# TensorE's loop over pairs of heads in the second block, written out

**Trace summary.** One profiled execution on the slowest core, in us unless ns is written; L12 is line 12 of the kernel. 1 busy time (PEld: TensorE's weight loads), 2 busy tenths in 40 slices (PEclk: granted clock), 3 DMA queues, 4 the chain that ended last, 5 costly groups with the idle time before them and its releaser, 6 DMA issues.

```text
span 2062.8 us, 30994 instructions
## 1 busy us (share of the span) xinstructions
PE 1986.6 (96%) x11858; PEld 1703.2 (83%) x11858; DVE 1058.8 (51%) x1616; ACT 736.9 (36%) x1158; POOL 62.1 (3%) x112
## 2 busy tenths in 40 slices
PE   6999988999999999999999999999998989999998
PEld 5777766888887888887899999989898879999886
DVE  4666665666425355552535554555555455444433
ACT  4333332333124233232335545555532243223322
POOL 2000000000002000000100000000000010000000
PEclk8999988999999999999999999999999999999999
DMA  5322212222233233223222222222222313333331
GB/s 157 73 62 69 61 41 62 72 71 65 88 114 97 86 92 90 86 89 113 82 82 75 70 83 63 82 63 72 63 62 64 110 41 112 92 92 92 92 110 53
DMA packets 244005, 167.30 MB, mean 81 GB/s; under 512 B 5294, under 2 KB 231702, under 8 KB 243911
## 3 DMA queue, kind: packets, MB, share of 16 engines
q1 hardware_dynamic: 242224, 160.98, 27.5%
q10 hardware_dynamic: 1286, 4.23, 0.6%
q0 software_dynamic: 400, 0.72, 0.1%
HBM read 163.81 MB, written 2.10 MB: 80 GB/s over the span
## 4 chain that ended last, share of the span: by engine, by line
PE 77%; issue 18%; DVE 3%; ACT 1%; POOL 0%; ACTq 0%; POOLq 0%; DVEq 0%
PE pj L1580 9%; PE pj L1582 9%; PE pj L1581 9%; PE pj L1153 5%; PE pj L1152 5%; PE pj L1154 5%; PE zz L1153 2%; PE zz L1152 2%; PE zz L1154 2%; PE pj L1209 2%; PE zz L1209 2%; PE pj L1211 2%; PE pj L1210 2%; PE zz L1211 2%; PE zz L1210 2%
## 5 line engine op out<-in xcount | busy, mean ns | idle before, releaser
L1857 DVE TENSOR_TENSOR w_lo<-raw,w_hi 128x1024 fp32r<-128x1024 f32 x299 | 365.5, 1222 | 314.6 <-ACT w_hi L618 309.7
L618 ACT ACTIVATE w_hi<-raw 128x1024 fp32r<-128x1024 f32 x299 | 314.6, 1053 | 210.0 <-PE tr L1211 139.9
L1580 PE MATMUL pj<-x_hi,w_hi 128*128 128x258 f32 (+1 forms) x1280 | 368.1, 288 | 4.4 <-issue 4.4
L1582 PE MATMUL pj<-x_hi,w_lo 128*128 128x258 f32 (+1 forms) x1280 | 361.8, 283 | 0.0
L1581 PE MATMUL pj<-x_lo,w_hi 128*128 128x258 f32 (+1 forms) x1280 | 361.8, 283 | 0.0
L1152 PE MATMUL pj<-x_hi,w_hi 128*128 128x512 f32 x760 | 308.8, 406 | 5.3 <-ACT m_cvin L787 3.7
L1153 PE MATMUL pj<-x_lo,w_hi 128*128 128x512 f32 x760 | 303.4, 399 | 0.0
L1154 PE MATMUL pj<-x_hi,w_lo 128*128 128x512 f32 x760 | 300.8, 396 | 0.0
L1580 PEld LDWEIGHTS pj<-x_hi,w_hi 128*128 128x128 f32 x1280 | 241.5, 189 | 8.7 <-issue 4.8
L1581 PEld LDWEIGHTS pj<-x_lo,w_hi 128*128 128x128 f32 x1280 | 241.9, 189 | 0.8
L1582 PEld LDWEIGHTS pj<-x_hi,w_lo 128*128 128x128 f32 x1280 | 242.1, 189 | 0.0
(11 more groups left out here) (557 smaller groups left out, 3525.5 us busy)
## 6 DMA issues: line engine op xcount, KB each, us to landing
raw<-in_l_w_in_dram SPq DMA_DIRECT2D x113, 512.0 KB, 4.0
raw<-in_w_in_dram SPq DMA_DIRECT2D x64, 512.0 KB, 4.1
raw<-in_w_up_gate_dram SPq DMA_DIRECT2D x44, 512.0 KB, 3.8
raw<-in_l_w_out_dram SPq DMA_DIRECT2D x32, 512.0 KB, 3.6
raw<-in_w_down_dram SPq DMA_DIRECT2D x22, 512.0 KB, 3.5
raw<-in_w_proj_conv_dram SPq DMA_DIRECT2D x8, 512.0 KB, 4.1
raw<-in_w_proj_attn_dram SPq DMA_DIRECT2D x8, 512.0 KB, 4.2
raw<-in_w_out_dram SPq DMA_DIRECT2D x8, 512.0 KB, 3.5
```

What stands on the lines that cost most here:

```text
L618: act.activation(w_hi[:, slot], raw[:, slot], ACT.Copy).then_inc(hi_done, 1)
L1580: pe.matmul(dst, w_hi[:, slot, k, :], hi[:, k, tok], start=(k == 0), stop=False)
L1582: ins = pe.matmul(dst, w_lo[:, slot, k, :], hi[:, k, tok], start=False, stop=(k == KD - 1))
L1857: dve.tensor_tensor(w_lo[:, slot], raw[:, slot], w_hi[:, slot].bitcast(F32), ALU.subtract).then_inc(lo_done, 1)
```

**Starting point.**

| what | us |
|---|---|
| time, median of 3 runs | 2067.83 (2063.57 to 2068.09) |
| time of the profiled execution | 2064.51 |
| span of the profiled execution | 2062.8 |
| TensorE matmul busy | 1986.6 (96%) |
| TensorE weight load busy | 1703.2 (83%) |
| VectorE busy | 1058.8 (51%) |
| ScalarE busy | 736.9 (36%) |
| mean share of the DMA engines' time, queue q1 | 27.5% |

**Task.**

```python
h = xn @ w_in
b_c, c_c, h_c, q, k, v, g_conv, g_attn = jnp.split(h, list(splits), axis=-1)
y_conv = b_c * causal_dwconv_2(c_c * h_c, conv_w_mix)
branch_conv = y_conv @ w_proj_conv
o = stick_breaking_attention(q.reshape(hd), k.reshape(hd), v.reshape(hd))
branch_attn = o.reshape(bsz, seq_len, D_ATTN) @ w_proj_attn
...
# in stick_breaking_attention, for each block of 128 queries:
z = jnp.einsum("bqhd,bkhd->bhqk", qb, kb) * scale
log_beta = jax.nn.log_sigmoid(z)
log_fail = jnp.where(causal, log_beta - z, 0.0)
survive = lax.cumsum(log_fail, axis=3, reverse=True) - log_fail
a = jnp.where(causal, jnp.exp(log_beta + survive), 0.0)
o = jnp.einsum("bhqk,bkhd->bqhd", a, vb)
```

**Modification.** The loop over passes on TensorE becomes a Python loop, so that pairs 2 to 7 stand in TensorE's program one after another, with the numbers in their waits fixed. The other engines' programs stay as they are.

```diff
             pair(0, 0, prev=False, prev2=False, first=True)
             pair(1, 1, prev2=False)
-            with pe.Fori(0, NP // 2 - 1) as i:
-                pair(i * 2 + 2, 0)
-                pair(i * 2 + 3, 1)
+            for p in range(2, NP):
+                pair(p, p % 2)
             pair(NP, 0, "conv")
```

**Predicted.** The prediction took TensorE to bound the kernel where the change acts. From 2067.8 us it subtracted 4.4 us for two pauses, giving 2063.4 us, and a few tenths more for slower first matmuls: 2063.2 us, range 2059.5 to 2067.5 us.

**Effect.** The edit hardly moved the run time (-0.3%).

With the loop written out the kernel took 2058.24 us, the median of 7 runs (2057.78 to 2059.53), beside 2066.92 us for 7 runs of the kernel before (2062.39 to 2068.44). The ratio is 0.997 with a 95% interval of 0.996 to 0.9979, a gain of about 6 us (4 to 8), while the two medians lie 8.7 us apart.

The account below looks back on a forecast made before the run.

Parts of the forecast that it names:

- The cause of the gain: At the two turns of TensorE's loop over pairs: writing it out removes pauses of 2.38 and 2.03 us, 4.4 us together.
- The path to the end: Behind the loop: TensorE's wait for c_lo moves forward with VectorE's work, so the removed pauses should reach the end.
- VectorE's and ScalarE's own loops: In the loop over pairs: both engines keep their turns, which fall in their idle half; no size given.
- The slower side: In the six written pairs: code fetched too slowly, one 2.4 us pause each, about 2078 us; slower by over 0.3%: 0.08.
- The size: Whole kernel: 2063.2 us, 0.2% faster; chance of within 0.3% 0.76, of faster by over 0.3% 0.16.
- a few tenths more for the slower first matmuls after a pause: On TensorE behind the two turns: a few tenths of a us gained beyond the 4.4 us of pauses.
- The base of the sum: Whole kernel before the change: 2067.8 us, from which the 4.4 us of pauses was subtracted.

**Why the prediction was right or wrong.**

**The cause of the gain, which was forecast.** The profile before had two pauses of TensorE, 2.38 and 2.03 us, at the turns of its loop, and I took them for what the change removes. That was right. With the pairs written out two pairs take 117.4 us wherever they stand, where the second and third pass had taken 119.8 and 119.0. Three loops of one pass each, whose waits are still counted from a register but which never jump back, took 2059.05 us beside 2063.97 us for the loop of three passes. So the main cause of the gain is that the jump back of the long loop is gone: TensorE stopped 2.0 to 2.6 us each time. It stopped because the body, 978 matmuls, is too long to be kept and must be fetched again. With matmuls left out of the loop so that the body has 850, the pauses stayed at 4.0 us together; with 722 they were gone, and the instructions moved fell from 1.15 to 0.84 MB, where the step from 978 to 850 had only taken them from 1.20 to 1.15 MB.

**The path to the end.** I expected that TensorE's wait behind the loop, for VectorE's c_lo (the last rest of the convolution), would move forward and not swallow the gain. That held: the wait was 4.3 us before and after, and c_lo came 5.96 us earlier, of which 1.4 us had been gained ahead of the loop; 5.0 us reached the end. VectorE's and ScalarE's own loops stayed hidden; TensorE waits for neither in the six pairs.

**The slower side.** The rival was that straight code might not be fetched as fast as it runs, which I put at 2078 us. It did not come about: six pairs in a row run without one wait for issue.

**The size, which was too small.** I forecast 2063.2 us, a gain of 4.6, and likeliest no more than 0.3%. Measured were 2058.24 us, below the range of 2059.5 to 2067.5, and a ratio of 0.997, just at 0.3%. The term that failed is "a few tenths more for the slower first matmuls after a pause". In the one profile there was then, the clock stayed at 1.00 behind both pauses. In all profiles together the granted clock fell to 0.50 behind three of seven pauses, in two of them for over 3 us. With one turn left in the loop, the pair across the turn took 3.74 us more than one without: 2.17 us of pause and 1.57 us of lower clock. In a second profile of the unchanged kernel two turns cost 6.48 us, with the clock lowered behind one of them; in the first profile it was lowered behind neither, and they cost 4.53 us. So a sum read from that one execution is too small for others: the span of the second profile was 8.4 us longer than the changed kernel's, near the 8.7 us between the first medians, and 6.48 us of it are the two turns.

The base of the sum was too high as well, which moved the forecast time the same way. The 2067.83 us I subtracted from was the median of 3 runs; 31 later runs of the same kernel have 2063.97 us, from 2061.79 to 2068.58. That is 3.9 of the 5.0 us by which the forecast time lay too high. Against those 31 runs, two kernels without a turn in this loop lie 4.9 and 4.6 us lower (2059.05 and 2059.38 us), nearer to the forecast gain than the first comparison's 8.7 us between medians of 7. That the forecast gain of 4.6 us agrees with them is in part luck, as the sum had the pauses right and took almost nothing for the clock.

The scatter goes with the mean clock granted in each execution. Of the 31 runs the 15 with 0.983 or more took 2061.79 to 2063.96 us, the 12 with 0.981 or 0.982 took 2063.97 to 2065.53 us, and the 4 below that 2068.03 to 2068.58 us. How much of this is the clock behind the turns and how much the clock elsewhere the traces of single executions don't settle. The clock of the first 30 us was 0.89 of full speed in both profiles of the kernel before and 1.00 in that of the changed one, but that alone doesn't explain the 1.4 us gained ahead of the loop: the kernel with one turn left had 0.89 there too, and it reached the first of pair 2's transposes 1.3 us before the changed kernel did. Nor is it settled why the kernel with one turn lay at 2063.38 us, close to the 2063.97 us of that with two.

The Trainium skill, Runtime: NRT & Kernel Launch, section Instruction fetch mechanics, says that a taken branch to code outside the window that is held forces a fetch before execution goes on. The trace agrees: pauses of 2.0 to 2.6 us at the turns, and 73, 71 and 69 instruction packets with two turns, one and none. The same section gives TensorE's instruction memory as 2048 instructions and also speaks, of the engines in general, of only two blocks of 256. A feed-forward loop of 720 matmuls, each with a weight load of its own, turned without a pause and without being fetched again, so for TensorE the measurement decides against two blocks.

**What to carry to other kernels.**

Look in the chain of waits for "issue" at the turn of a loop, on the engine that sets the time: here it was 1.9 to 2.6 us each time, and only in the loop whose body was long. Write such a loop out, or make its body shorter; a loop that turns without a pause can stay, as the feed-forward loop did with 144 and with 720 matmuls in a pass. Price a pause of TensorE with what follows it: the granted clock of the next microseconds, not the gap alone.

**What the runs showed of the hardware.**

- A jump back made TensorE pause nowhere at 720 and 722 matmuls in the body, and for 1.9 to 2.6 us at 850 and 978. The limit lies between 722 and 850 here, and was not narrowed further. Whether a pass is fetched again shows in the instruction queue: 70 packets at 850, 51 at 722.
- After a pause of 2.2 us, with TensorE busy in all of the 4.7 us ahead of it, the granted clock can fall to 0.50 for over 3 us: 17 matmuls in 3.3 us in place of 44 in 4.8. It fell behind pauses of 2.06, 2.17 and 2.29 us and stayed at 1.00 behind four of 1.92, 2.03, 2.38 and 2.56 us, so the length of the pause alone doesn't set it. What does was not found out.
- Registers in semaphore waits cost TensorE nothing: two pairs took 117.4 us with them and without them.
